# First mixer (convolution) over all tokens at once, by channel tiles

**Profiler page.** One profiled execution on the slowest core, in us unless ns is written; L12 is line 12 of the kernel. 1 busy time (PEld: TensorE's weight loads), 2 busy tenths in 40 slices (PEclk: granted clock), 3 DMA queues, 4 the chain that ended last, 5 costly groups with the idle time before them and its releaser, 6 DMA issues.

```text
span 1610.4 us, 24511 instructions; the slowest of 8 cores (1600.8 to 1610.4 us)
## 1 busy us (share of the span) xinstructions
PE 1463.2 (91%) x8748; PEld 712.4 (44%) x8748; DVE 784.3 (49%) x1297; ACT 491.2 (30%) x814; POOL 66.3 (4%) x120
## 2 busy tenths in 40 slices
PE   3899846759999999999998999999999999999995
PEld 1356424524443444444444444454344444444442
DVE  2355454764656543342546546545526261625356
ACT  4264573761310111101034544644010101010144
POOL 1110000110000000000000000000000000000000
PEclk9899977979999999999999999999999999999998
DMA  6776378454134121210302666562404030211013
GB/s 160 183 134 129 76 129 108 83 80 69 26 69 97 25 53 27 44 36 14 66 1 50 122 106 122 106 119 53 79 1 79 1 70 10 53 27 27 1 59 158
DMA packets 80835, 114.80 MB, mean 71 GB/s; under 512 B 60127, under 2 KB 63711, under 8 KB 72750
## 3 DMA queue, kind: packets, MB, share of 16 engines
q0 software_dynamic: 14976, 73.93, 25.7%
q1 hardware_dynamic: 63630, 35.10, 10.1%
q10 hardware_dynamic: 2112, 4.19, 0.8%
HBM read 168.85 MB, written 19.99 MB: 117 GB/s over the span
## 4 chain that ended last, share of the span: by engine, by line
PE 77%; DVE 7%; ACT 5%; issue 5%; DMA 4%; SPq 0%; POOL 0%; DVEq 0%; ACTq 0%; POOLq 0%
PE ps L355 64%; PE ps L386 4%; PE ps L553 3%; PE ps L370 2%; DVE HT L1046 2%; DMA WVB<-wv 1%; DVE XT L1156 1%; PE ps L442 1%; DMA XT<-xt 1%; ACT CONV L829 1%; DVE YF L1453 1%; ACT HT L740 1%; PE ps L416 1%; ACT L748 1%; ACT VB L877 1%
## 5 line engine op out<-in xcount | busy, mean ns | idle before, releaser
L355 PE MATMUL ps<-HT,RB 128*128 128x512 bf16 x3328 | 736.8, 382 | 5.4 <-DVE XT L1156 2.0
L355 PEld LDWEIGHTS ps<-HT,RB 128*128 128x128 bf16 x3328 | 323.8, 98 | 394.2 <-issue 18.2
L355 PE MATMUL ps<-HID,RB 128*128 128x512 bf16 (+1 forms) x1760 | 330.0, 342 | 19.7 <-DVE XT L1156 15.2
L1156 DVE TENSOR_TENSOR XT<-ps,XT 128x512 f32<-128x512 f32 (+1 forms) x480 | 267.0, 594 | 46.7 <-PE ps L355 45.9
L355 PEld LDWEIGHTS ps<-HID,RB 128*128 128x128 bf16 x1760 | 148.9, 98 | 198.0 <-issue 41.0
L1149 DVE TENSOR_TENSOR HID<-ps,SGB 128x512 bf16<-128x512 f32 (+1 forms) x110 | 64.2, 597 | 246.7 <-PE ps L355 223.8
L1149 DVE TENSOR_TENSOR HID<-ps,SG 128x512 bf16<-128x512 f32 (+1 forms) x110 | 64.0, 595 | 224.1 <-PE ps L355 195.6
L841 ACT ACTIVATE SGB<-ps 128x512 f32<-128x512 f32 (+1 forms) x110 | 57.2, 523 | 363.6 <-PE ps L355 362.4
L841 ACT ACTIVATE SG<-ps 128x512 f32<-128x512 f32 (+1 forms) x110 | 57.4, 523 | 356.3 <-PE ps L355 343.1
L386 PE MATMUL ps<-HT,RA 128*128 128x512 bf16 x512 | 123.5, 401 | 24.3 <-DVE GST L1062 10.8
L740 ACT ACTIVATE HT<-XT 128x1024 bf16<-128x1024 f32 (+2 forms) x52 | 75.1, 1450 | 144.4 <-PE ps L355 70.8
(11 more groups left out here) (135 smaller groups left out, 862.2 us busy)
## 6 DMA issues: line engine op xcount, KB each, us to landing
RB<-w_in POOLq DMA_DIRECT2D x16, 1024.0 KB, 11.9
RA<-w_pw POOLq DMA_DIRECT2D x20, 512.0 KB, 8.4
RB<-w_gate POOLq DMA_DIRECT2D x10, 1024.0 KB, 12.6
RB<-w_up POOLq DMA_DIRECT2D x10, 1024.0 KB, 7.5
RB<-w_down POOLq DMA_DIRECT2D x10, 1024.0 KB, 8.9
RB<-w_out POOLq DMA_DIRECT2D x8, 1024.0 KB, 14.4
y_p<-YF SPq DMA_DIRECT2D x8, 1024.0 KB, 4.1
XT<-xt ACTq DMA_DIRECT2D x4, 1024.0 KB, 7.6
```

What stands on the lines that cost most here:

```text
L355: ins = pe.matmul(PS[b][:, :cols], w, x, start=(i == 0), stop=(i == len(pairs) - 1))
L1156: dve.tensor_tensor(out=xtile(t, m), in0=PS[banks.of[("dm", l, s, t, m)]][:, :w], in1=xtile(t, m), op=ALU.add).then_inc(*n.tick("xd", l, s ...
```

**Starting point.**

- time, median of 3 runs: 1610.51 us
- the profiled execution, its own time: 1611.48 us
- its span on the slowest core: 1610.4 us
- PE busy: 1463.2 us, 91%
- DVE busy: 784.3 us, 49%
- ACT busy: 491.2 us, 30%
- DMA traffic: 114.80 MB, mean 71 GB/s

**Task.**

```python
def _conv_mixer(h, ctx, w_pw1, b_pw1, w_dw, b_dw, ln_g, ln_b, w_pw2, b_pw2):
    a = h @ w_pw1 + b_pw1                                        # (B, L, 2D)
    glu = a[..., :D_MODEL] * jax.nn.sigmoid(a[..., D_MODEL:])    # (B, L, D)
    full = jnp.concatenate([ctx.astype(glu.dtype), glu], axis=1)
    conv = lax.conv_general_dilated(full, w_dw[:, None, :], window_strides=(1,), padding='VALID',
        dimension_numbers=('NWC', 'WIO', 'NWC'), feature_group_count=D_MODEL) + b_dw
    y = jax.nn.silu(_layernorm(conv, ln_g, ln_b))
    out = y @ w_pw2 + b_pw2
    return out, full[:, -(CONV_WIDTH - 1):]
```

**Modification.** The two halves go. pw1 runs for one channel tile over all five token tiles, then the convolution of a channel tile three back runs over all 2048 + 64 columns (256 + 16 a group, instead of 128 + 16 and 128), so that each WTB is made once. The convolution's result is staged in fp32 (STG), stored to a DRAM tensor csc, and read back by channel into CH0 (tokens 0 to 1023 and the 64) and CH1 (tokens 1024 to 2047); CH1 lies over the staging buffers and is read after the last convolution. The sums stay in the convolution's layout, and TensorE spreads mean and root to all 128 partitions of the channel layout, with one fp32 matmul of 64 columns for each phase (new functions spread_mean, spread_root). Subtraction, scaling and SiLU are done by token tile in the channel layout, all of it after the last convolution. Copies of the halo between the halves go, and GpSimd no longer squares for the next norm. pw2 now takes tiles 0, 1, 4, 2, 3, with the products of the first SwiGLU slice for tile 0 ahead of tile 3.

```diff
-NW = 5
-NWV = 2
+UP = 2 * HC
+UC = UP + 16
+NW = 4
+NWV = 3
+NST = 2
...
-    banks = Banks(1, 7)
+    banks = Banks(2, 6)
...
+UNITS = [(c, t) for t in range(NT) for c in range(3)] + [(c, t) for c in range(3, 8) for t in range(NT)]
+UNIT = {ct: u for u, ct in enumerate(UNITS)}
+
+
+def u_at(t):
+
+    return {0: 0, 1: HC // 2, 2: HCS, 3: HCS + HC // 2, 4: HC}[t]
+
+
+CH_PARTS = {0: [(0, 4), (4, 5), (5, 6), (6, 7), (7, 8)], 1: [(0, 4), (4, 8)]}
+LN_ORDER = [0, 1, 4, 2, 3]
...
-    gsc = [nc.dram_tensor(f"gsc{i}", [128, 2, NPH, columns(i // 4)], BF16, kind="Internal").ap() for i in range(8)]
-    ysc = nc.dram_tensor("ysc", [4, 128, 32, HCS], BF16, kind="Internal").ap()
+    gsc = [nc.dram_tensor(f"gsc{c}", [128, NPH, UC], BF16, kind="Internal").ap() for c in range(8)]
+    csc = nc.dram_tensor("csc", [8, 128, 8, UC], F32, kind="Internal").ap()
...
+        def conv(c):
+            ga = GA[c % 3]
+            pe.wait_ge(*n.at(f"gsi{c % 3}", c))
+            pe.wait_ge(*n.at("gah", c % 3))
+            pe.wait_ge(*n.at(f"hr{c % 3}", c))
+            for g in range(8):
+                if g == 4 and c > 0:
+                    conv_stat(c - 1)
+                p = 4 * c + g // 2
+                b, before = banks.take(("cv", c, g))
+                pe.wait_ge(*n.at("free", *before))
+                if g % 2 == 0:
+                    pe.wait_ge(*n.at("wt", p))
+                wt = WTB[p % NW]
+                o = PS[b][:, 0:2 * HCS].rearrange("p (a u) -> p a u", a=2)[:, :, 0:HC]
+                for s in range(NSH):
+                    pe.matmul(o, wt[:, g % 2, s, :], ga[:, g, 4 - s:4 - s + UP].rearrange("p (a u) -> p a u", a=2),
+                              start=(s == 0), stop=(s == NSH - 1))
+                for s in range(NSH):
+                    new = ga[:, g, 4 + UP:4 + UC] if s == 0 else GAH[c % 3][:, g, 4 - s, :]
+                    ins = pe.matmul(PS[b][:, HC:HCS], wt[:, g % 2, s, :], new, start=(s == 0), stop=(s == NSH - 1))
+                if g % 2 == 1:
+                    ins.then_inc(*n.tick("wu", p))
+                    n.mark(("cv", c, g), ("wu", p))
...
+        def spread(bank, key, source, t, after):
+
+            pe.wait_ge(*n.at(*after))
+            nq, w = (4, 16) if t == 4 else (8, 64)
+            for q in range(nq):
+                ins = pe.matmul(PS[bank][:, q * w:(q + 1) * w], SELF[:, q:q + 1].broadcast_to([128, 128]),
+                                source[:, u_at(t):u_at(t) + w], start=True, stop=True)
+            ins.then_inc(*n.tick(key, t))
+
+        def spread_mean(t):
+            if t == 0:
+                pe.wait_ge(*n.at("self"))
+            spread(0, "bcm", MEAN, t, ("lns", *ln_after(t)) if ln_after(t) else ("l0",))
+
+        def spread_root(t):
+            spread(1, "bcr", RS2, t, ("lnm", *ln_after(t)) if ln_after(t) else ("l4",))
 
...
+        for c in range(3, 8):
+            for t in range(NT):
+                sigmoid(c, t)
+            conv(c - 3)
+        conv(5)
+        conv(6)
+        conv(7)
...
+        spread_mean(0)
+        spread_root(0)
+        spread_mean(1)
+        spread_root(1)
+        for m in range(8):
+            pw2(0, m)
+            if m == 3:
+                spread_mean(4)
+            if m == 5:
+                spread_root(4)
+        spread_mean(2)
+        spread_root(2)
         for m in range(8):
             pw2(1, m)
         norm_stat("f0", 0)
         for m in range(8):
             pw2(4, m)
+        spread_mean(3)
+        for m in range(8):
+            pw2(2, m)
+        spread_root(3)
+        norm_stat("f0", 1)
         pe.wait_ge(*n.at("rbs2", -2))
         pe.wait_ge(*n.at("rbs3", -1))
         for j in range(4):
             gate_up(0, 0, j, 0, gate0, up0, "f0")
-            if j == 1:
-                norm_stat("f0", 1)
+        norm_stat("f0", 4)
+        for m in range(8):
+            pw2(3, m)
         for j in range(4):
...
+        def ln_sub(t, lo=0, hi=4):
+            for i, (c0, c1) in list(enumerate(ln_steps(t)))[lo:hi]:
+                if i == 0:
+                    dve.wait_ge(*n.at("bcm", t))
+                for k, (a, b) in enumerate(CH_PARTS[0 if t == 4 else t // 2]):
+                    if a < c1 and b > c0:
+                        dve.wait_ge(*n.at(f"ch{0 if t == 4 else t // 2}_{k}"))
+                x = ln_view(t, c0, c1)
+                dve.tensor_tensor(out=x, in0=x, in1=ln_row(0, t, c1 - c0), op=ALU.subtract).then_inc(*n.tick("lns", t, i))
...
+        ln_sub(0)
+        ln_mul(0)
+        ln_sub(1)
+        ln_mul(1)
+        ln_sub(4)
+        ln_mul(4)
         for m in range(8):
             add_pw2(0, m)
-        conv(1, 2)
-        conv(1, 3)
-        conv_var(1)
-        for m in range(8):
+        ln_sub(2)
+        for m in range(4):
             add_pw2(1, m)
-            if m == 0:
-                dve.wait_ge(*n.at("ccs", 1, 7))
-            ln(1, m)
-            if m == 4:
-                norm("f0", 0)
+        ln_mul(2)
+        for m in range(4, 8):
+            add_pw2(1, m)
         for m in range(8):
             add_pw2(4, m)
-        dve.wait_ge(*n.at("yo0", 1))
-        dve.wait_ge(*n.at("yo1", 1))
...
+        def conv_out(c, part):
+            sp.wait_ge(*n.at("cve", c, 4 * part + 3))
+            sp.dma_start(out=csc[c][:, 4 * part:4 * part + 4, :], in_=STG[c % NST][:, 4 * part:4 * part + 4, :]) \
+                .then_inc(*n.tickd(f"cvo{c % NST}", c, part))
+            if part == 1:
+                n.mark((f"cvo{c % NST}", c), (f"cvo{c % NST}", c, 1))
...
+        def conv_in(h, k):
+
+            c0, c1 = CH_PARTS[h][k]
+            lo, w = (0, HCS) if h == 0 else (HCS, HC)
+            for c in range(c0, c1):
+                sp.wait_ge(*n.at(f"cvo{c % NST}", c))
+            v = csc[c0:c1].rearrange("c (q i) b u -> b i (c q) u", q=NPH)
             for b in range(8):
-                sp.dma_start(out=HTH[0][16 * b:16 * b + 16, 4 * half:4 * half + 4, :].rearrange("p c (q u) -> p c q u", q=NPH),
-                             in_=v[b][:, :, :, 0:HC]).then_inc(*n.tickd(f"yi{half}", h, b))
-            n.mark((f"yi{half}", h), (f"yi{half}", h, 7))
...
+        sp.wait_ge(*n.at("cst", 7, 1))
+        sp.wait_ge(*n.at("wt", 31))
+        sp.wait_ge(*n.at("cv", 7, 7))
+        conv_in(1, 0)
+        conv_in(1, 1)
```

More of the change, by code:

```diff
@@ L147, in square_pieces @@
         return [0, 2, 4, 6], 2
-    if site == "f1":
-        return [0, 4], 4
-    return [0], 8
+    if site == "cn" and t == 0:
+        return [0, 2, 4, 6], 2
+    return [0, 4], 4
 def gate_up_order():
@@ L228, in at @@
         return nc.alloc_sbuf_tensor_at(name, list(shape), dt, offset=m_lo + off)
[L230 to L236, removed]
@@ L242, in build @@
-    WVI = [w[:].bitcast(I32).rearrange("p (g s) -> p g s", g=8) for w in WVB]
[L243 to L247, removed]
+    G32 = at("G32", [128, 8, 32], F32, O_W + 14656)
@@ new lines, in build @@
+    WVB = [at(f"WVB{i}", [128, 8 * NSH * NPH * 2], BF16, O_CC + 8704 + 1280 * i) for i in range(NWV)]
+    WVI = [w[:].bitcast(I32).rearrange("p (g s) -> p g s", g=8) for w in WVB]
+    GAH = [at(f"GAH{i}", [128, 8, 4, 16], BF16, O_CC + 12544 + 1024 * i) for i in range(3)]
+    O_MR = O_CC + 15616
+    MEAN = at("MEAN", [128, UC], F32, O_MR)
+    RS2 = at("RS2", [128, UC], F32, O_MR + 1088)
+    G32B = at("G32B", [128, 8, 64], F32, O_MR + 2176)
+    CH = [at("CH0", [128, 8, NPH, HCS], F32, O_CH0), at("CH1", [128, 8, NPH, HC], F32, O_CH1)]
@@ L334, in last_ht_user, with ln_view, ln_row, ln_steps @@
         return ("um", 0 if site == "sg" else 1, 5, 3, t)
+    def ln_view(t, c0, c1):
+        if t == 4:
+            return CH[0][:, c0:c1, 0:4, HC:HCS]
+        return CH[t // 2][:, c0:c1, :, (t % 2) * 64:(t % 2) * 64 + 64]
+    def ln_row(bank, t, nc_):
+        nq, w = (4, 16) if t == 4 else (8, 64)
+        return PS[bank][:, 0:nq * w].rearrange("p (q u) -> p q u", q=nq).unsqueeze(1).broadcast_to([128, nc_, nq, w])
+    def ln_steps(t):
+        return [(0, 8)] if t == 4 else [(c, c + 2) for c in range(0, 8, 2)]
+    def ln_step_of(t, c):
+        return 0 if t == 4 else c // 2
+    def ln_after(t):
+        i = LN_ORDER.index(t)
+        return (LN_ORDER[i - 1], len(ln_steps(LN_ORDER[i - 1])) - 1) if i else None
     def ring(i):
@@ L369, in norm_stat, with pw1 @@
                     pe.wait_ge(*n.at("sqa", site, t, c))
-                ins = pe.matmul(PS[b][:, :w], ONESM[:], ht(t, c, swapped=(site != "cn")), start=(c == 0), stop=(c == 7))
+                ins = pe.matmul(PS[b][:, :w], ONESM[:], ht(t, c), start=(c == 0), stop=(c == 7))
             ins.then_inc(*n.tick("ms", site, t))
[L373 to L379, removed]
+        def pw1(c, t):
+            u, w = UNIT[(c, t)], TILES[t][1]
+            for i, key in enumerate(("p1a", "p1g")):
+                if i == 0 and t == 0:
+                    pe.wait_ge(*n.at(f"ra{c % 4}s", c))
                 b, before = banks.take((key, u))
@@ L389, in pw1 @@
```

(271 more changed lines are left out.)

555 lines of the change are left out of this document (151 added, 404 removed).

**Forecast.** PE does not set the mixer's time alone: it idles 54 us in three stretches, waiting for WTBs and the normed half. 1610.5 - 55 + 20 + 5 + 5 = 1585.5 us; predicted 1585 us, 1563 to 1610 in 8 of 10 cases.

**After the run.** Run time went down by 0.53%.

The kernel after takes 1600.8 us (median of 4 runs, 1599.4 to 1604.47) against 1610.68 us before in the same comparison: ratio 0.9947, 95% interval 0.9934 to 0.9959. It is 10 us faster, where 25 us were forecast. In some executions the cores of a die run at a lower clock and the time is longer; the ratios leave these out, the medians count them, which moves none given here by more than 1 us.

What follows compares the result with a forecast made beforehand.

Steps and rivals of the forecast that it cites:

- the credit of 55 us to the pw1 and convolution stretch: pw1 and convolution: would run nearly without gaps, saving 55 us, about what PE idled in three mixer stretches.
- 5 us net: pw2, end of mixer: PE stalls behind tile 2's subtraction; 5 us added, set against 19 us idled there before.
- The costs of the end: After the last convolution: about 20 us where nothing fills PE, 5 us net for stalls, 5 us for spread matmuls.
- The spread matmuls: End of mixer: 72 small fp32 matmuls fall mostly into gaps; 5 us added, a guess.
- The transfer of CH1: End of mixer: 4.2 MB in rows of 512 bytes at 102 GB/s takes 41 us, beside the first SwiGLU weights.
- The halved WTB work: Mixer: removes half the WTB work, 32 x 0.82 = 26 us of DVE, with loads DVE waited 36.1 us for.
- The other cause: Mixer: norm of half 0 between gated products on DVE and ACT makes PE idle; no separate size given.
- The strongest way to slower: fp32 staging slows steady part, drain waits over 40 us for CH1; gain 25, cost 45, 1630 us; slower chance 0.14.

Runs made afterwards that it cites:

- wide rows: Against the change: CH0 and CH1 reads take one run of 4 to 4.6 KB per partition, same bytes, values in wrong places; 1591.54 us, ratio 0.9883 to before.
- bf16 and wide rows: Against the change: staging, DRAM tensor and CH in bf16, CH reads in wide rows too, values in wrong places; 1574.8 us, ratio 0.978 to before.

**Why the prediction was wrong.**

**What was measured and why.** The kernel became 10 us faster, not 25 us. The stretch of pw1 and convolution, up to the last layer norm sums, runs nearly without gaps (PE busy 78.78 of 80 us from 120 to 200 us) and saves 37 us, not the 55 us credited to it. The work behind it, up to the first down product of the SwiGLU block, takes 28 us longer. The main cause of the small gain is the trip of the convolution's result through DRAM in fp32, which costs 23 us: with only the staging buffers, their DRAM tensor and the buffers read back in bf16 the kernel took 1577.85 us against 1600.8, with the same number of DMA packets and the same time for a subtraction on DVE.

**The step that failed: the credit of 55 us to the pw1 and convolution stretch.** It was the sum of what PE idled in three windows of 40 us of the kernel before: 21.3, 13.8 and 18.8 us. The last window, 320 to 360 us, lies behind the last layer norm sums (301.5 us), in pw2, and its idle time is this:

```profile
331.20 1.05 PE L355 MATMUL ps<-HTS,RA 128*128 128x64 bf16 x8 [10.72 <-DVE XT L1138]
334.32 1.04 PE L355 MATMUL ps<-HTS,RA 128*128 128x64 bf16 x8 [2.08 <-DVE XT L1138]
337.45 1.94 PE L355 MATMUL ps<-HTS,RA 128*128 128x64 bf16 x16 [2.08 <-DVE XT L1138]
343.31 1.04 PE L355 MATMUL ps<-HTS,RA 128*128 128x64 bf16 x8 [3.93 <-DVE XT L1138]
```

These 19 us are no part of the stretch that was credited, and the sum used them a second time: the stall of PE behind the subtraction of tile 2 was put at 5 us net "against the 19 us that PE idled in the last stretch before". Counted once, the credit is 36 us and the sum about 1604 us. Measured were 37 us (301.5 - 16.6 - 247.8; the 16.6 us are pw2 of tile 0, which lay ahead of that point before) and 1600.8 us.

**What the sum left out: the DMA engines, which the front and the end share.** From 215 us on the first half is read back (4.7 MB) while the last tiles are still stored, and the last convolution waits 13.38 us for a staging buffer whose stores are queued behind eight reads. With these two stores queued ahead of the eight reads, and nothing else changed, the sums ended at 232.4 us instead of 247.8, which is 52.5 us of gain for the front. So the idea that the norm of half 0 and the waits in the old halves would go can yield nearly the whole 55 us. But the end then took 41 us longer than before instead of 28 us, mostly since PE's wait for the last part of CH0 grew from 17.2 to 28.3 us, and the kernel stayed at 1601.64 us. The sum had two separate prices for the front and the end; both use the DMA engines, which are full from 213 to 316 us (share 1.14, and 1.12 with the stores moved). With the staging in bf16 the front gained 47 us and the end took 12 us longer. The Trainium skill, DMA: Bandwidth & Descriptors, section "Issuing engines are not separate DMA queues", says that transfers started by the sync and GpSimd engines run on the same 16 DMA engines and interleave. The trace agrees: from 200 to 340 us the queue with stores and reads takes 73.2% of the engines' time and GpSimd's weights another 17.8%.

**The costs of the end, forecast as 20, 5 and 5 us, 30 together,** came out as 28 us. The total is near by luck, as its parts were not as told. The spread matmuls, put at 5 us as a guess, took 23.6 us of PE: those of tiles 0 and 1 (12.6 us) while pw2 could not start anyway, the other 11 us between products. The way through DRAM weighed more (17.0 us of waiting for CH0). The wait for CH1, put in the 5 us net, costs 12 us: from the start of pw2 to the first down product of the SwiGLU block the change took 115.6 us, and kernels whose reads had half the bytes, or the same bytes in wide rows (with the values in the wrong places), and no wait for CH1, took 104 us. The transfer of CH1 was put at 41 us by a rate of 102 GB/s. Measured were 107 GB/s where CH1 has the engines to itself. That the two agree is luck in part, as the 102 GB/s were the mean of a stretch in which the packets were nearly all under 512 bytes and the engines not always full. CH1's last part came at 315.9 us, 68 us after the last sums, which its reads wait for, since CH0's last reads and 3 MB of weights went between.

**The halved WTB work was named as one of two causes of the gain.** It is not needed for it: with every WTB made twice in a row the kernel took 1595.39 us. The other cause, the norm taken out from between the gated products, is argued from the trace before (PE idle 35 us from 200 to 280 us, with the norm's subtractions and multiplications in the chain); no run put it back, and the loads of the tables, halved too, were not tested by themselves.

**The strongest way to slower** was half right. It said that the fp32 stores would slow the steady part and that the end would wait over 40 us for CH1. The steady part did not suffer (PE busy 78.78 of 80 us with the DMA engines at a share of 0.70). The end did wait for CH1, but for 12 us and not for 40.

**What to carry to other kernels.**

When idle time is credited to a change, take it only from the stretch that the change makes dense, up to a point of work that both kernels share, and spend it once. When a change moves data through DRAM at the end of a phase that was just made dense, add up the bytes of the hand-over, reads, stores and prefetched weights together, and divide by the rate of a stretch with such rows; if that exceeds the work left to hide it, moving one transfer forward may gain nothing (1601.64 against 1600.8 us here), while half the bytes gained 23 us and wider rows 9 us. A wait named at one instruction is not its price: take it away and see whether the next wait grows by as much.

**What the runs showed of the hardware.**

The reads of CH1 into SBUF, where they had the DMA engines to themselves on the profiled core and all eight cores were at work, ran at 95 GB/s with rows of 256 bytes (staging in bf16, 258 to 273 us), 107 GB/s with 512 bytes (270 to 295 us), 137 GB/s with 2 KB (bf16 and wide rows, 254 to 266 us) and 154 GB/s with 4 KB (wide rows, 270 to 295 us). The Trainium skill, DMA: Bandwidth & Descriptors, section "Specifications", gives 512 bytes as the least transfer for line rate. The trace does not agree here, 107 against 154 GB/s, and the measurement decides. And halving the rows from 512 to 256 bytes did not double the cost of a byte, as would be if each packet had one price: 107 against 95 GB/s. Row size is not all, though. In the kernel after, from 264 to 268 us, where the last reads of CH0 (rows of 576 bytes, of one channel tile) are under way, the same core moved 226 GB/s. Each of these reads fills only 16 of the 128 partitions; whether that, or what the other cores read meanwhile, holds the rate of CH1 down, no run shows.

The fp32 spread is dearer than its columns suggest. PE's timeline of the run with bf16 staging has at full clock:

```profile
285.58 1.89 PE L445 MATMUL ps<-MEAN,SELF 128*128 128x64 f32 x16
```

The program issues 8 matmuls of 64 columns there and the trace has 16, 1.89 us for all, 0.24 us for each of the program's. The same timeline has 8 matmuls of 512 columns in bf16 (a norm's sums, at 302.91 us) in 1.89 us too: a 64-column fp32 matmul cost what a 512-column bf16 one did. All ten spreads of mean and root at this pace would be about 17 us of PE (8 x 1.9 + 2 x 0.96, an estimate). In the kernel after they took 23.6 us, as some ran at the lower clock level (0.50 granted from 272.5 to 276 us), where one took 3.65 us.
